# Another order of homes, early matmuls on ones, and four latent token blocks in one piece ahead of the recurrence gates

## What was changed

- The list of homes: load 13 (the second of GR) and those behind it take the homes that KV's weights leave; home 5, which QA's weight holds, is moved from the first list to the head of the ring. The ring's order is another throughout.
- TensorE begins with 16 matmuls of 128x128 on ones into a bank that is written later, and ScalarE with an activation on one column of ones.
- The sum of squares follows column block 1 of LX, and the broadcast of the row factors block 2.
- The four latent blocks run in one piece, the gates of the first direction behind them. ScalarE takes the latent norms ahead of gates 0 and 1, and the scaled latents ahead of gates 2; VectorE takes the rows of the rotary key and the key norm ahead of the first gated inputs.

```diff
--- before.py
+++ after.py
@@ -38,6 +38,7 @@
 C_LY, C_G = C_LX + W, C_LX + 2 * W
 
 
+WARM = 16
 PRM = {}
 N_PRM = 0
 for _name, _n in (("g1", KD), ("g2", KD), ("gq", QL // P), ("gkv", 1), ("cw", TAPS * NB), ("cb", NB),
@@ -105,8 +106,9 @@
 LATE = list(range(RAW_BASE, RAW_BASE + 8))
 OLD_GATES, OLD_XC, OLD_XS, *OLD_LRU = range(RAW_BASE + 8, RAW_BASE + 15)
 AFTER_LX, AFTER_KV = (LATE[1], LATE[3]), (LATE[0], LATE[2], *LATE[4:])
-FIRST_HOMES = [0, 1, 2, 3, 4, *AFTER_LX, 5, *AFTER_KV]
-RING = [0, 1, 2, 3, 4, *AFTER_LX, 5, *AFTER_KV[:2], OLD_GATES, OLD_XC, *OLD_LRU, OLD_XS, *AFTER_KV[2:]]
+FIRST_HOMES = [0, 1, 2, 3, 4, *AFTER_LX, *AFTER_KV]
+RING = [5, 0, 1, 2, 3, 4, AFTER_LX[0], OLD_GATES, OLD_XC, AFTER_LX[1], *AFTER_KV[:3], OLD_LRU[0], OLD_XS, *OLD_LRU[1:],
+        *AFTER_KV[3:]]
 RAW_SLOTS = len(RING)
 SLOT = [0, 1, 2, 3, 4, 5, *FIRST_HOMES]
 SLOT += [RING[i % RAW_SLOTS] for i in range(N_LOADS - len(SLOT))]
@@ -210,8 +212,8 @@
         rope_k = const("ropek", NT * ROPE).rearrange("p (t a n) -> p t a n", t=NT, a=2)
         rope_q = const("ropeq", 2 * OWN).rearrange("p (a n) -> p a n", a=2)
 
-        MS, RSTD, RDUP, KSS, KMS, KR2, KF, QSS, QMS, QR2, FROW, MX, NBIAS, PSUM_E, RSUM, SS2, MS2, RD2, SSF, MSF, RF, HALF_R = (
-            0, 4, 8, 12, 16, 20, 24, 28, 29, 30, 31, 32, 36, 40, 44, 48, 49, 50, 51, 53, 55, 56)
+        MS, RSTD, RDUP, KSS, KMS, KR2, KF, QSS, QMS, QR2, FROW, MX, NBIAS, PSUM_E, RSUM, SS2, MS2, RD2, SSF, MSF, RF, HALF_R, FIRST = (
+            0, 4, 8, 12, 16, 20, 24, 28, 29, 30, 31, 32, 36, 40, 44, 48, 49, 50, 51, 53, 55, 56, 60)
 
         def stat(c, n=1):
             return st[:, c:c + n]
@@ -508,6 +510,8 @@
                 nc.scalar.activation(x_hl[:, k, 0, :], raw_slot(X_LOADS[k // 4])[:, SEQ * (k % 4):SEQ * (k % 4) + SEQ], ACT.Copy,
                                      scale=par("g1", k)).then_inc(x_high, 1)
 
+            act.wait_ge(const_ready, 1)
+            nc.scalar.activation(stat(FIRST), ones[:, 0:1], ACT.Copy)
             act.wait_ge(prm_in, 16)
             for i in range(2):
                 x_hi(i)
@@ -574,15 +578,15 @@
                 nc.scalar.activation(diag[:, t, :], ps[:, B_KV[t // 2], KVW * (t % 2):KVW * (t % 2) + KVL], ACT.Square,
                                      scale=stat(RSTD + t), accum_out=stat(KSS + t)).then_inc(kss_ready, 1)
 
+            for t in range(NT):
+                latent_norm(t)
             gates(0)
             gates(1)
-            for t in range(NT):
-                latent_norm(t)
-            gates(2)
             act.wait_ge(kf_ready, 1)
             for t in range(NT):
                 nc.scalar.activation(lat[:, t, :], ps[:, B_KV[t // 2], KVW * (t % 2):KVW * (t % 2) + KVL], ACT.Copy,
                                      scale=stat(KF + t)).then_inc(lat_ready, 1)
+            gates(2)
             gates(3)
 
             native_done(act, "QA", 0)
@@ -809,8 +813,6 @@
                     dve.wait_ge(scan_ready, NB + 2 * n + 2)
                     nc.vector.tensor_tensor(hs[:, n, :], hs[:, n, :], h[:, OWN - 1::-1], ALU.add).then_inc(hs_ready, 1)
 
-            gated_input(0)
-
             def rope_rows(t):
 
                 kv_wait(dve, t)
@@ -822,12 +824,13 @@
 
 
             rope_rows(0)
-            gated_input(1)
             rope_rows(1)
             dve.wait_ge(kss_ready, NT)
             nc.vector.tensor_scalar(stat(KMS, NT), stat(KSS, NT), 1.0 / KVL, EPS, ALU.mult, ALU.add).then_inc(kms_ready, 1)
             dve.wait_ge(kr2_ready, 1)
             nc.vector.tensor_tensor(stat(KF, NT), stat(KR2, NT), stat(RSTD, NT), ALU.mult).then_inc(kf_ready, 1)
+            gated_input(0)
+            gated_input(1)
             gated_input(2)
             gated_input(3)
 
@@ -973,6 +976,9 @@
                 lru_in_by(u, i, n, 0, 1)
                 return lru_in_by(u, i, n, 0, 0, stop=stop)
 
+            pe.wait_ge(const_ready, 1)
+            for _ in range(WARM):
+                mm(ps[:, B_SS, 0:P], ones[:, :], ones[:, :], start=True, stop=True)
             for i in range(2):
                 pe.wait_ge(x_high, i + 1)
                 pe.wait_ge((first_half, w_half)[i], 1)
@@ -1002,14 +1008,13 @@
                             used(ins, u)
                 if n < NB - 1:
                     ins.then_inc(lx_done, 1)
-                if n == 0:
-
-                    pe.wait_ge(const_ready, 1)
+                if n == 1:
+
                     pe.wait_ge(sq_step, 4)
                     for t in range(NT):
                         ins = mm(ps[:, B_SS, t:t + 1], sq[:, 0, P * t:P * t + P], ones[:, 0:1], start=True, stop=True)
                     ins.then_inc(ss_done, 1)
-                if n == 1:
+                if n == 2:
 
                     pe.wait_ge(diag_ready, NT)
                     for t in range(NT):
@@ -1087,10 +1092,10 @@
 
             latents(0)
             latents(1).then_inc(kv_done, 1)
+            latents(2)
+            used(latents(3), UNITS_OF["KV"][1])
             lru_gates(0)
             lru_gates(1)
-            latents(2)
-            used(latents(3), UNITS_OF["KV"][1])
             lru_gates(2)
             lru_gates(3)
             pe.wait_ge(rdup_ready, 1)
```

## The program it belongs to

```python
h = rmsnorm(x, norm1_g)
q_a, kv_a, k_rope_raw, lru_x, lru_y, gate_logits = split(h @ w_in)      # 256, 128, 32, 512, 512, 2048
attn = mla_mixer(q_a, kv_a, k_rope_raw, ...) @ w_o_attn                 # 8 heads, latent keys and values
xc   = conv1d(lru_x, 4 taps)
r, i = sigmoid(xc @ w_r + b_r), sigmoid(xc @ w_i + b_i)                 # two directions, 4 blocks of 128
a    = exp(-8 * r * softplus(-lam))
hh   = scan(a, i * xc * sqrt(1 - a*a)) forward + backward
rec  = (gelu(lru_y) * hh) @ w_o_lru
x    = x + (sigmoid(g_attn) * attn + sigmoid(g_rec) * rec) @ w_out
h2   = rmsnorm(x, norm2_g)
x    = x + (silu(h2 @ w_ffn_gate) * (h2 @ w_ffn_up)) @ w_ffn_down       # 1024 -> 2816 -> 1024
out  = rmsnorm(x, final_g)
```

## Baseline

| | before |
|---|---|
| time, median of 3 runs | 220.97 us (220.01 to 220.99) |
| profiled execution, its own time | 221.32 us |
| its span on the slowest core (core 6) | 219.5 us |
| spans of the 8 cores | 213.1 to 219.5 us |
| busy: PE, DVE, ACT, POOL | 186.2, 80.1, 70.8, 22.3 us |
| HBM read, mean rate | 62.90 MB, 288 GB/s |
| mean granted clock of core 6 | 0.919 of full speed |

### One profiled run, no edit

One profiled execution on the slowest core, in us unless ns is written; L12 is line 12 of the kernel. 1 busy time (PEld: TensorE's weight loads), 2 busy tenths in 40 slices (PEclk: granted clock), 3 DMA queues, 4 the chain that ended last, 5 costly groups with the idle time before them and its releaser, 6 DMA issues.

```text
span 219.5 us, 2255 instructions; the slowest of 8 cores (213.1 to 219.5 us)
## 1 busy us (share of the span) xinstructions
PE 186.2 (85%) x863; PEld 97.2 (44%) x863; DVE 80.1 (37%) x157; ACT 70.8 (32%) x122; POOL 22.3 (10%) x53
## 2 busy tenths in 40 slices
PE   0099969999999999999988798999998996567770
PEld 0078858897777853343483232333332232121210
DVE  0276756696230799348992402001002000020103
ACT  0557801319593988497241001030000001000001
POOL 2011010250170224001120000100000000000000
PEclk9999866999889998889999999988898889999998
DMA  5999999998003999999999999999999999999921
GB/s 69 257 332 306 310 349 325 330 333 319 37 1 118 293 310 318 330 328 336 351 327 328 345 345 343 351 325 355 330 319 323 332 256 336 344 327 354 379 116 48
DMA packets 10236, 63.32 MB, mean 288 GB/s; under 512 B 1264, under 2 KB 1264, under 8 KB 3952
## 3 DMA queue, kind: packets, MB, share of 16 engines
q1 hardware_dynamic: 10224, 63.16, 87.7%
HBM read 62.90 MB, written 0.26 MB: 288 GB/s over the span
## 4 chain that ended last, share of the span: by engine, by line
PE 45%; issue 36%; DMA 5%; DVE 5%; SPq 3%; ACT 3%; POOL 1%; POOLq 0%; DVEq 0%
PE ps L1073 15%; PE ps L1032 7%; DMA raw<-in_wts 5%; PE ps L969 5%; SPq L387 2%; PE ps L1060 2%; PE ps L1045 2%; PE ps L1046 2%; ACT lru L529 2%; PE ps L1044 2%; PE ps L1166 2%; PE ps L1127 2%; PE ps L1154 1%; PE ps L1153 1%; DVE lru L717 1%
## 5 line engine op out<-in xcount | busy, mean ns | idle before, releaser
L969 PE MATMUL ps<-x_hl,w_hi 128*128 128x512 f32 x64 | 23.2, 467 | 10.4 <-ACT w_hi L516 10.4
L1073 PE MATMUL ps<-late,mix 128*64 128x512 f32 (+1 forms) x88 | 19.6, 580 | 3.8 <-DMA late<-in_wts 3.8
L969 PEld LDWEIGHTS ps<-x_hl,w_hi 128*128 128x128 f32 x64 | 15.0, 236 | 13.8 <-issue 10.4
L427 POOL TENSOR_TENSOR st<-st,nhalf 128x1 f32<-128x1 f32 (+1 forms) x5 | 3.7, 743 | 132.4 <-DVE st L944 76.3
L1032 PE MATMUL ps<-xc,gw 128*128 128x512 f32 x32 | 16.6, 656 | 0.0
L1073 PE MATMUL ps<-raw,mix 128*64 128x512 f32 (+1 forms) x72 | 15.6, 575 | 0.6 <-DMA raw<-in_wts 0.4
L921 DVE SCALAR_TENSOR_TENSOR s_buf<-ps,st,s_buf 128x512 f32<-128x512 f32 (+1 forms) x2 | 1.4, 686 | 36.8 <-issue 25.3
L663 ACT ACTIVATE s_buf<-ps,st 128x512 f32<-128x512 f32 (+1 forms) x3 | 2.0, 652 | 38.7 <-PE ps L1073 38.7
L969 PE MATMUL ps<-x_hl,w_lo 128*128 128x512 f32 x32 | 13.8, 469 | 0.0
L1073 PEld LDWEIGHTS ps<-late,mix 128*64 128x64 f32 x88 | 6.1, 139 | 15.5 <-issue 9.6
L559 ACT ACTIVATE lru<-lru,dec 128x512 f32<-128x512 f32 x16 | 12.1, 814 | 0.0
(11 more groups left out here) (182 smaller groups left out, 294.1 us busy)
## 6 DMA issues: line engine op xcount, KB each, us to landing
raw<-in_wts SPq DMA_DIRECT2D x17, 1024.0 KB, 22.0
late<-in_wts SPq DMA_DIRECT2D x17, 1024.0 KB, 17.6
lru<-in_wts SPq DMA_DIRECT2D x8, 1024.0 KB, 29.4
late<-in_wts SPq DMA_DIRECT2D x4, 768.0 KB, 29.8
raw<-in_wts SPq DMA_DIRECT2D x3, 768.0 KB, 31.2
xc<-in_wts SPq DMA_DIRECT2D x2, 1024.0 KB, 26.2
xs<-in_wts SPq DMA_DIRECT2D x2, 1024.0 KB, 31.1
raw<-in_xT SPq DMA_DIRECT2D x3, 512.0 KB, 10.1
```

Of the source, the lines that this page charges most:

```text
L969: return mm(ps[:, n, :], unit(u, 2)[w][:, i, P * n:P * n + P], x_hl[:, k, x, :], start=start, stop=stop)
L1073: ins = mm(ps[OWN * side:OWN * side + OWN, bank, 0:width], lhs, raw_slot(l)[:, col:col + width], start=not i and not n, stop=i == count - ...
```

## On the chip

Run time went down by 5.5%.

| | before | after |
|---|---|---|
| time, median | 220.95 us (220.01 to 220.99) | 209.08 us (208.28 to 210.39) |
| ratio of the times, 95% interval | | 0.945 (0.936 to 0.955) |
| profiled execution, its own time | 221.32 us | 208.28 us |
| its span on the slowest core | 219.5 us (core 6) | 206.5 us (core 1) |
| DMA share, 54 to 67 us | 0.07 | 1.00 |

In some executions of any of these kernels the cores of one die are granted a lower clock and take over 1% longer than those of the other; the ratios and the times of the experiments leave these out.

A forecast was written before the change was run, and what follows sets the result against it. Behind about 54 us the weight stream and TensorE with its loads bound the kernel in turn. The stream gains 13 us less about 1, TensorE about 12; the smaller, 12 from 220.97, gives 209: predicted 209.2 us, 206.0 to 213.5.

The forecast's parts named there:

- The gap in the stream can go whole: Weight stream, 54 to 67 us: the next load is issued before the queue runs dry, so all 13 us go.
- A load may wait for the home of GR's first piece near 100 us: Weight stream near 100 us: a possible wait for that home takes about 1 us off the stream's 13 us gain.
- TensorE can follow by 12 us: TensorE: some 9 us of waits on loads from 175 to 213 us, plus 3 us at the front, about 12 us.
- the smaller of the two counts: Whole kernel: of the stream's gain (13 us less about 1) and TensorE's (about 12), the smaller sets the time, 209 us.
- the 3 us at the front: TensorE's front: one more column block ahead of the sum of squares fills 1.7 us of idling, about 3 us in all.
- the 1.7 us of idling: TensorE's wait for the sum of squares, until 29.68 us: filled by one more column block run ahead of it.
- The warm matmuls count nothing: Kernel start: they run while TensorE waits for the first data, the granted clock is full there, so nothing is counted.
- The last gates end no later: Gates behind the latents: the same work fills the same stretch, so the last gates end no later than before.
- the way to 224 us: Later gates delay recurrence and attention, the stream stalls on late homes: the gap moves, 3 us added; slower had chance 0.02.

## Afterwards

### Why the prediction was right

The forecast was 209.2 us, with 206.0 to 213.5 as its range; 209.08 us was measured, 5.5% under the 220.95 us before. The main cause is the weight stream: it stood still from 54 to 67 us (DMA share 0.07) because the next load in the in-order queue wanted the home (the buffer) that QA's weight held until 66.90 us, and in the FFN TensorE then waited 10.0 us for loads. In the changed kernel that load goes out at 49.72 us, the share is 1.00, and TensorE waits for no load on the slowest core. The new list of buffers alone took the time from 221.3 us (median beside it) to 214.33 us.

- **The gap in the stream can go whole.** It did. With the new list of homes alone the kernel took 214.33 us (ratio 0.967, 0.959 to 0.975), with everything but that list 216.23 us (0.978, 0.973 to 0.983); the homes are the larger part by the middle values, though the intervals touch, and the two add up to the whole. The end of the four latent blocks was forecast near 51 us and came at 49.5.
- **A load may wait for the home of GR's first piece near 100 us, which costs the stream 1 us.** That load did go out at 98.33 us, but the stream did not stop: the share was 0.98 from 95 to 100 and 1.01 from 100 to 105 us. This term was nothing.
- **TensorE can follow by 12 us, 9 of waits and 3 at the front, and the smaller of the two counts.** The frame was right for the slowest core: TensorE's side is the bound there now, and the span fell by 13.0 us, while the stream ran dry 16 us earlier (the DMA share fell below a half in the stretch from 210 to 211 us before and from 194 to 195 us after). On five of the other cores TensorE still waited 2.8 to 5.3 us for loads. The waits on the slowest core were 10.0 us, not 9.

  The step that was mis-sized is the 3 us at the front. The recurrence's input product, LX, which makes up the front, ended at 42.1 us before and 37.4 after (the issue of the first load into a buffer that it frees, median over the cores), 4.7 us; up to the mixers' output product the slowest core kept 4.4 us. The prediction counted the 1.7 us of idling and the work moved ahead; it left out what the idling did afterwards. On the slowest core the granted clock was 0.67 of full from 30 to 40 us, behind the wait for the sum of squares, and 0.50, the lower of its two levels, from 31.3 to 36.5 us. With the sum put back to its old place and all else changed, TensorE idled 2.71 us, the clock of that stretch was 0.83 instead of 1.00, LX ended at 42.3 us again and the kernel took 210.7 and 212.7 us against 207.6 us (one run) on the same chip. "TensorE: Matmul & The Clock Gate" of the Trainium skill, in "Part 1: The HAM clock gate", has TensorE at two rates, 1.2 and 2.4 GHz, the slower one after idling. The trace agrees: matmuls of 512 columns followed each other at 0.43 us behind the wait and at 0.23 us without it.

  That the total came within 0.2 us of the forecast is luck: the front and the waits were both sized too small, and a lower clock on the slowest core of the changed kernel (0.89 from 175 to 200 us, where it had been 0.98 from 175 to 213 us) took part of the surplus back.
- **The warm matmuls count nothing, as the granted clock is full there.** The count held within the intervals, the reason did not. The first eight real matmuls took 3.75 us before and 2.10 us after, both at a granted clock listed as 1.00. Without the 16 matmuls the kernel took 210.52 us, not to be told from 209.08 by its interval, and LX ended at 37.3 us. The 1.6 us were lost again: TensorE then waited longer for the split weights (3.8 us with the 16 matmuls against 3.1 without, on core 1 of two chips) and ran at a granted clock of 0.56 for some 4 us behind the second of these waits.
- **The last gates end no later.** They ended at 57.01 us against 62.67, earlier by the front and by more: nothing behind them was put off, so the way to 224 us, on which later gates would only have moved the gap, did not open.

What stays open: what the latents in one piece are worth (in two pieces again: 210.7 to 212.7 us, ratio 0.957, 0.946 to 0.968, against 0.945, 0.936 to 0.955, for the whole change; hardly a gap in the stream). The order of the ring behind the first 19 loads was changed together with the first list and not tried by itself; before, the DMA share was 0.96 from 67 to 134 us and 1.00 from 134 to 175 us, so there was little of the stream left to gain there. The early activation on ScalarE moved its table load from 6.26 to 0.72 us, ahead of the first data; it was not tried by itself. "ScalarE: Activation LUTs" of the Trainium skill, in "What ACT_TABLE_LOAD costs", has about 1283 ns for the load; the trace agrees with 1.28 us.

### What to carry to other kernels

In an in-order stream of loads, look for the stretch where the DMA share falls to nothing and ask which buffer the next load wants: giving it one that comes free earlier cost no work here and was worth 3.3%. Then see whether the engine that consumes the loads can follow; here it held 10 us of waits for loads, and it had become 4 to 5 us earlier. Which of the two is the bound can differ from core to core in one run: on another chip the changed kernel's TensorE waited for no load on four cores, at a granted clock of 0.81, and 8.6 to 9.9 us on the four at full clock, and only on the former did a later front lengthen the span (by about 5 us). Where TensorE must wait for another engine's result, put work that is ready ahead of it: behind the wait for the sum of squares the matmuls ran at half their rate for some 5 us. Not every wait cost this: behind one of 1.70 us, early in the changed kernel, they kept the full rate.

### What the runs showed of the hardware that was not expected

The granted clock in the profile does not show every slow matmul. With no work before them, eight matmuls of 512 columns took 3.75 us, and 2.09 us after the 16 warm ones, and the clock is listed as 1.00 in both. And the clock differs by core more than by kernel: from 134 to 175 us it was 0.86 to 0.90 on all cores of the changed kernel in the first runs, and on each of the two chips of the experiments 0.81 on some pairs of cores and 0.96 to 1.00 on the others.
